# A streaming-encoder block on eight cores: rows of the second norm kept in bf16, and the second FF product started slab by slab

## The chip, the cores and the metric

The kernel runs on the 8 NeuronCores of one Trainium2 chip. Each core computes one batch element of 2048 tokens by 1024 channels; the cores exchange nothing. The metric is the device time in microseconds of the slowest core.

## The reference

One layer, for each batch element, with `SEQ` 2048, `D_MODEL` 1024, `D_FF` 4096:

```
mod = silu(c) @ ada_w + ada_b                  # sh_m sc_m gt_m sh_f sc_f gt_f
h = rmsnorm(x, mix_pre_g) * (1 + sc_m) + sh_m
y = mixer(h)                                   # [pooling | retention], gated, then @ w_out
x = x + gt_m * rmsnorm(y, mix_post_g)          # this is x1

h = rmsnorm(x, ffn_pre_g) * (1 + sc_f) + sh_f  # the second norm
y = square(relu(h @ w_ff1)) @ w_ff2
x = x + gt_f * rmsnorm(y, ffn_post_g)
```

## The kernel before

The tokens are 16 tiles of 128, in 4 blocks of 4 tiles. Each engine runs a program written out by hand (`pe_program`, `act_program`, `dve_program`, `pool_program`, `sp_program`); the order on an engine is the order of the code, and engines wait for one another on counting semaphores. SP issues the loads and stores of tiles, GpSimd (POOL) issues the weight loads, each of which reads f32 from HBM and lands as 1 MB of bf16.

Up to 270 us: first norm, transposes, projections, retention. Then comes the mixer stage, four blocks of eight channel groups `dc`. TensorE computes gates and branches in `half_unit` (lines 732 and 743), ScalarE takes the sigmoid (990), VectorE multiplies and merges (1292, 1304). In blocks 1 to 3, behind every second `dc`, `w_out` (810) makes y for a tile of the block before, in bank 6. From y, `y_front` on ScalarE (1016) makes the sum of squares, `y_power` on GpSimd (384, 388) the root, `y_back` on VectorE (1357, 1361) computes `tmp` and adds it into `xs`, of which there are two buffers: that is x1. SP stores x1 to HBM (`x1d`, 329) and loads the next x tile (324) when the buffer is free.

The second norm needs of each x1 tile: a square with sum on ScalarE (`f_front`, 1020), a power on GpSimd, a scaling to bf16 on VectorE (`f_back`, 1366, makes `xn`), 8 transposes on TensorE (597) and an evacuation to `h2T` (or `h2E` for block 0), shared between ScalarE (1027) and VectorE. Before, x1 tiles 0 to 3 are loaded back into `stE` during block 2 of the mixer stage, and their transposes run in block 3. Tiles 4 to 15 are loaded back into `xs` in the FF stage (`prep`, 355), between the uses of `xs` for the residual.

The FF stage has four blocks. `ff1(b)` (851) makes 32 units of 128x512, in banks 4 and 5 in turn; ScalarE does the ReLU (1074) into `relu_sc`, VectorE squares it into `hidden` (1398). In block 0 the last four `w_out` (tiles 12 to 15) stand behind units 4, 10, 16 and 22. `ff2` (887) makes y of one tile from all 32 units, over eight weight slabs in the order 0, 2, 4, 1, 3, 6, 5, 7; for tiles 0 and 1, `ff2_pair` (871) goes slab by slab over both tiles. Banks 0 to 3 hold these y tiles; the y chain is as in the mixer stage, and SP stores the result. The buffers of the weights `w1` and `w2` lie over space that the mixer stage uses, so GpSimd issues their loads (513, 516) one after another, each behind its wait. `relu_sc[0]` lies over `xn[0]` and `xn[1]`; `w2[6]` lies over the 8 KB from `MB + 16 KB`.

Of the kernel before, what the change touches and what calls it, by code (L numbers as in the profile page):

```python
# [55 lines left out]
class Queue:  # L56
# [21 lines left out]
    "pool_t pool_rs pool_xn pool_tree pool_q pool_k pool_n pool_nb pool_y pool_f scr0 scr1 coef0 coef1 stE "  # L78
# [5 lines left out]
def build():  # L84
# [20 lines left out]
    x1_d = nc.dram_tensor("x1d", [S_TOK, D], F32, kind="Internal").ap()  # L105
    scr_d = nc.dram_tensor("scr", [2, D], F32, kind="Internal").ap()

    es = contextlib.ExitStack()
    with es:
# [72 lines left out]
        stE = at("stE", MB + 16 * KB, [128, D], F32)  # L182
        xnE = [at(f"xnE{i}", MB + 20 * KB + i * 2 * KB, [128, D], BF16) for i in range(2)]
# [34 lines left out]
        XN0 = [xn[0], xn[1], xnE[0], xnE[1]]  # L218
        W2ORDER = (0, 2, 4, 1, 3, 6, 5, 7)

        YF = (4, 10, 16, 22)

# [43 lines left out]
        XS_LD, XS_ST, XS_WHO = {}, {}, {}  # L266
        ld, st_, last = [0, 0], [0, 0], [None, None]
        for key in ([("m", t) for t in range(NT)]
                    + [k_ for b in range(NB) for k_ in (
                        ([("p", b + 1, 0), ("p", b + 1, 1)] if b < 3 else []) + [("f", b * 4)]  # L270
                        + ([("p", b + 1, 2)] if b < 3 else []) + [("f", b * 4 + 1)]
                        + ([("p", b + 1, 3)] if b < 3 else []) + [("f", b * 4 + 2), ("f", b * 4 + 3)])]):
            s_ = key[-1] % 2
            XS_WHO[key] = last[s_]
            XS_ST[key] = st_[s_]
            ld[s_] += 1
            XS_LD[key] = ld[s_]
            if key[0] != "p":
                st_[s_] += 1
            last[s_] = key  # L280

        def pn(b, tl):

            return b * 4 + tl + 1


        def sp_program(eng):
# [20 lines left out]
            def slot_free(key):  # L308
                s_ = key[-1] % 2
                before = XS_WHO[key]  # L310
                if before is None:
                    q.wait_ge(sem["pool_q" if s_ == 0 else "pool_k"], NT)
                elif before[0] == "p":
                    q.wait_ge(sem["dve_xn"], pn(before[1], before[2]))
                else:
                    q.wait_ge(sem[f"xo{s_}"], 16 * XS_ST[key])

            def res_load(key, src):
                t = key[1]
                slot_free(key)  # L320
                if key[0] == "f":
                    q.wait_ge(sem["xo0"], 16 * 8)
                    q.wait_ge(sem["xo1"], 16 * 8)
                eng.dma_start(out=xs[t % 2][:], in_=src[t * 128:(t + 1) * 128, :]).then_inc(sem[f"xs{t % 2}"], 16)

            def res_store(key, dst):
                t = key[1]
                q.wait_ge(sem["dve_y"], t + 1 + (NT if key[0] == "f" else 0))
                eng.dma_start(out=dst[t * 128:(t + 1) * 128, :], in_=xs[t % 2][:]).then_inc(sem[f"xo{t % 2}"], 16)

            def residual(key, src, dst):
                res_load(key, src)
                res_store(key, dst)

            def early(tl):

                q.wait_ge(sem[f"xo{tl % 2}"], 16 * (tl // 2 + 1))
                if tl:
                    q.wait_ge(sem["dve_xn"], tl)
                eng.dma_start(out=stE[:], in_=x1_d[tl * 128:(tl + 1) * 128, :]).then_inc(sem["stE"], 16)  # L340

            res_load(("m", 0), x_d)
# [7 lines left out]
            def prep(b, tl):  # L350
                t = b * 4 + tl
                s_ = tl % 2
                slot_free(("p", b, tl))
                q.wait_ge(sem[f"xo{s_}"], 16 * (t // 2 + 1))
                eng.dma_start(out=xs[s_][:], in_=x1_d[t * 128:(t + 1) * 128, :]).then_inc(sem[f"xs{s_}"], 16)

            for b in range(NB):
                nxt = b + 1 < NB
                if nxt:
                    prep(b + 1, 0)  # L360
                    prep(b + 1, 1)
                residual(("f", b * 4), x1_d, out_d)
                if nxt:
                    prep(b + 1, 2)
                residual(("f", b * 4 + 1), x1_d, out_d)
                if nxt:
                    prep(b + 1, 3)
                residual(("f", b * 4 + 2), x1_d, out_d)
                residual(("f", b * 4 + 3), x1_d, out_d)
            for s_ in range(2):  # L370
                q.wait_ge(sem[f"xo{s_}"], 16 * 16)


        def pool_program(eng):
# [161 lines left out]
            for b in range(NB):  # L536
                for dc in range(8):
                    if b == 2 and dc % 2 == 0:
                        f_power(dc // 2)
                    if b and dc % 2:  # L540
                        y_power(b * 4 - 4 + dc // 2)
# [11 lines left out]
            w1_load(6)  # L553
            for tl in range(4):
                y_power(12 + tl)
                if tl == 0:
# [6 lines left out]
                elif tl == 2:  # L563
                    q.wait_ge(sem["pe_h2"], 4)
                    w2_load(6)
# [4 lines left out]
            for b in range(NB):  # L570
                nxt = b + 1 < NB
                if nxt:
                    f_power(b * 4 + 4)
                    f_power(b * 4 + 5)
                for tl in range(4):
                    y_power(NT + b * 4 + tl)
                    if nxt and tl < 2:
                        f_power(b * 4 + 6 + tl)


        def pe_program(eng):
# [232 lines left out]
            def early_back(tl):  # L814

                q.wait_ge(sem["dve_xn"], tl + 1)
                q.wait_ge(sem["dve_ytmp"], 8 + tl)
                transposes(psb(6), XN0[tl], 8).then_inc(sem["pe_h2"], 1)

            for b in range(NB):  # L820
                for dc in range(8):
# [4 lines left out]
                    if b == 3 and dc % 2 == 0:  # L826
                        early_back(dc // 2)
                    if b and dc % 2:
# [6 lines left out]
                        if b == 3:  # L835
# [3 lines left out]
            def ff1(b):  # L839
                h_t = h2E if b == 0 else h2T[b % 2]  # L840
                q.wait_ge(sem["dve_h2"], b * 4 + 4)
                for f in range(32):
# [5 lines left out]
                    else:  # L848
                        q.wait_ge(sem["dve_e"], last_unit_on(4 + n) + 1)
                    for k in range(8):  # L850
# [26 lines left out]
            def ff2(b, tl):  # L877
                t = b * 4 + tl
                yb = (t % 2) * 2
                q.wait_ge(sem["dve_hid"], b * 32 + 32)  # L880
                q.wait_ge(sem["dve_ytmp"], NT + t - 1)
                for half in range(2):
                    n = 0
                    for s_ in W2ORDER:
                        q.wait_ge(sem[f"w2_{s_}"], 16)
                        for f in range(s_ * 4, s_ * 4 + 4):
                            ins = eng.matmul(ps[:, yb + half, :], lhsT=hidden[:, f, tl * 128:(tl + 1) * 128],  # L887
                                             rhs=w2[s_][:, f % 4, half * 512:(half + 1) * 512], start=n == 0, stop=n == 31)
                            n += 1
                ins.then_inc(sem["pe_y"], 1)  # L890

            def h2_back(b, tl):
                t = b * 4 + tl
                q.wait_ge(sem["dve_xn"], pn(b, tl))
# [3 lines left out]
            for b in range(NB):  # L898
                ff1(b)
                for tl in range(4):  # L900
# [5 lines left out]
                    if b < 3 and tl < 2:  # L906
                        h2_back(b + 1, tl)
                    elif b < 3 and tl == 2:
                        h2_back(b + 1, 2)
                        h2_back(b + 1, 3)  # L910


        def act_program(eng):
# [105 lines left out]
            def f_front(n, src, dst, c0):  # L1019
                eng.activation(out=dst[:], in_=src[:], func=AF.Square,  # L1020
                               accum_out=stat[:, c0:c0 + 1]).then_inc(sem["act_fsq"], 1)
# [9 lines left out]
            for b in range(NB):  # L1031
                for dc in range(8):
                    for g in range(2):
                        m = b * 16 + dc * 2 + g
                        if m >= 4:
                            gate_esc(m)
                    if b == 2 and dc % 2 == 0:
                        tl = dc // 2
                        q.wait_ge(sem["stE"], 16 * (tl + 1))
                        f_front(tl, stE, XN0[tl], (4 + tl) * 3)  # L1040
                    if b == 3 and dc % 2 == 0:
# [6 lines left out]

            def prep_front(b, tl):
                s_ = tl % 2  # L1050
                q.wait_ge(sem[f"xs{s_}"], 16 * XS_LD[("p", b, tl)])

                if b == 1:
                    q.wait_ge(sem["dve_hid"], 32)
                q.wait_ge(sem["pe_h2"], b * 4 + tl - 1)
                f_front(b * 4 + tl, xs[s_], xn[s_], (4 + tl) * 3)
# [7 lines left out]
            for b in range(NB):  # L1064
                nxt = b + 1 < NB
                if b == 1:

                    q.wait_ge(sem["dve_ytmp"], NT)
                for f in range(32):
# [8 lines left out]
                if nxt:  # L1078
                    prep_front(b + 1, 0)
                    prep_front(b + 1, 1)  # L1080
                y_front(NT + b * 4, 0, 24)
# [401 lines left out]
```

## Time and profile before

| | before |
|---|---|
| time, median of 2 runs | 983.79 us (980.79 to 986.79) |
| the profiled execution | 980.12 us |
| its span, slowest core | 978.5 us |
| TensorE busy | 871.3 us (89%) |
| VectorE busy | 424.3 us (43%) |
| ScalarE busy | 303.4 us (31%) |
| GpSimd busy | 228.6 us (23%) |
| chain that ended last, TensorE's share | 73% |
| mean granted TensorE clock, both dies | 0.974, 0.976 |

The span is from the first to the last instruction of a core. Busy time of TensorE is modelled from pipelined matmuls. A wait is idle time of an engine, put down to the instruction that ended it; the engine is named first, then what it waited for. In the FF stage TensorE runs 128x512 matmuls nearly back to back at 0.216 us each.

### The profile page before, as it was taken

What the parts mean: (1) busy time and instruction counts of PE and PEld (TensorE: products, weight loads), DVE (VectorE), ACT (ScalarE), POOL (GpSimd) and SP (SyncE); (2) the same over time, 40 slices, a digit from 0 to 9 for tenths busy, and PEclk for the clock granted to TensorE, in tenths of its full rate; (3) what the DMA queues carried; (4) which work ended last, traced back from release to release, by engine and by line L of the source; (5) the groups of instructions that cost most, each with busy time, mean ns of one, the idle gap of its engine ahead of it and who ended that gap; (6) DMA issues with size and microseconds to landing.
All of it is one profiled execution on the core that took longest, in us unless ns stands there. A gap on an engine that the chain in (4) does not pass through costs nothing.

```text
span 978.5 us, 13792 instructions; the slowest of 8 cores (971.5 to 978.5 us)
## 1 busy us (share of the span) xinstructions
PE 871.3 (89%) x4834; PEld 420.3 (43%) x4834; DVE 424.3 (43%) x742; ACT 303.4 (31%) x574; POOL 228.6 (23%) x328
## 2 busy tenths in 40 slices
PE   0557879999589999999999985999999999999996
PEld 0423335555344444444444442444444444444442
DVE  3424957777443454546544313344143332343122
ACT  3233225566522223433333203133122332133100
POOL 5885566766310002110211001000010000000000
PEclk9989979999899999999999997999999999999998
DMA  9998049957657328752299943300231001310021
GB/s 174 212 215 152 1 50 163 160 68 87 86 78 153 72 98 137 196 114 101 55 181 197 200 97 110 108 1 5 83 107 66 1 22 65 109 44 0 1 86 65
DMA packets 52595, 95.91 MB, mean 98 GB/s; under 512 B 2720, under 2 KB 34736, under 8 KB 52528
## 3 DMA queue, kind: packets, MB, share of 16 engines
q0 software_dynamic: 37664, 43.13, 32.4%
q1 hardware_dynamic: 14864, 51.91, 15.8%
q8 instruction: 40, 0.66, 0.3%
q14 instruction: 27, 0.22, 0.1%
HBM read 121.36 MB, written 16.79 MB: 141 GB/s over the span
## 4 chain that ended last, share of the span: by engine, by line
PE 73%; DMA 8%; DVE 6%; POOL 6%; issue 5%; ACT 1%; POOLq 0%; SPq 0%; DVEq 0%; ACTq 0%
PE ps L851 23%; PE ps L887 16%; PE ps L732 11%; PE ps L653 8%; PE ps L810 6%; PE ps L743 5%; POOL xnb L403 3%; DMA w<-w_ff 3%; DMA xs<-x1d 2%; PE ps L597 2%; DMA out<-xs 1%; DMA cf<-cf 1%; POOL srs L388 1%; DVE hT L1161 1%; DMA wbr_s<-w_br 1%
## 5 line engine op out<-in xcount | busy, mean ns | idle before, releaser
L887 PE MATMUL ps<-w,hidden 128*128 128x512 bf16 x896 | 197.9, 383 | 7.1 <-DVE hidden L1398 5.4
L851 PE MATMUL ps<-h2T,w 128*128 128x512 bf16 x768 | 166.2, 379 | 0.0
L384 POOL TENSOR_SCALAR stat<-stat 128x1 f32<-128x1 f32 x48 | 10.2, 213 | 589.0 <-ACT junk L1016 379.6
L887 PEld LDWEIGHTS ps<-w,hidden 128*128 128x128 bf16 x896 | 87.8, 99 | 113.9 <-issue 12.4
L1398 DVE TENSOR_TENSOR hidden<-relu 128x512 bf16<-128x512 f32 x128 | 87.8, 691 | 104.9 <-ACT relu L1074 104.9
L1074 ACT ACTIVATE relu<-ps 128x512 f32<-128x512 f32 x128 | 76.4, 597 | 140.4 <-PE ps L851 127.0
L851 PEld LDWEIGHTS ps<-h2T,w 128*128 128x128 bf16 x768 | 75.1, 98 | 90.6 <-issue 0.5
L1016 ACT ACTIVATE junk<-ps 128x1024 bf16<-128x1024 f32 x32 | 32.7, 1022 | 196.2 <-PE ps L887 124.2
L1357 DVE SCALAR_TENSOR_TENSOR tmp<-ps,stat,coef_f 128x1024 f32<-128x1024 f32 x16 | 20.5, 1283 | 141.6 <-POOL stat L388 141.6
L990 ACT ACTIVATE esc<-ps,cc 128x512 f32<-128x512 f32 x64 | 43.6, 687 | 85.9 <-PE ps L732 85.9
L1292 DVE TENSOR_TENSOR esc<-esc,ps 128x512 f32<-128x512 f32 x64 | 42.7, 683 | 43.6 <-PE ps L743 43.6
L732 PE MATMUL ps<-hT,gate_sg 128*128 128x512 bf16 x256 | 60.5, 379 | 0.5 <-DVE esc L1292 0.5
L732 PE MATMUL ps<-hT,gate 128*128 128x512 bf16 x256 | 60.6, 379 | 0.0
L810 PE MATMUL ps<-wo,mergedT 128*128 128x512 bf16 x256 | 57.9, 379 | 0.0
L851 PE MATMUL ps<-h2T_early,w 128*128 128x512 bf16 x256 | 56.1, 379 | 0.0
L597 PE MATMUL ps<-cb,xnb 128*128 128x128 bf16 x128 | 11.9, 247 | 47.2 <-POOL xnb L403 47.1
L403 POOL TENSOR_SCALAR xnb<-xr,srs 128x1024 bf16<-128x1024 f32 x16 | 47.0, 2940 | 4.5 <-POOL srs L388 4.2
L1357 DVE SCALAR_TENSOR_TENSOR tmp<-ps,stat,coef_m 128x1024 f32<-128x1024 f32 x16 | 20.5, 1283 | 63.6 <-POOL stat L388 63.6
L743 PE MATMUL ps<-retoutT,wbr_s 128*128 128x512 bf16 x128 | 33.7, 387 | 10.1 <-DMA wbr_s<-w_br 10.1
L1361 DVE TENSOR_TENSOR xs<-xs,tmp 128x1024 f32<-128x1024 f32 x32 | 39.2, 1225 | 5.9 <-DVE tmp L1357 5.9
L647 PE MATMUL ps<-hT,w_g 128*128 128x512 bf16 x128 | 30.5, 403 | 9.6 <-ACT sgT L946 9.6
L810 PEld LDWEIGHTS ps<-wo,mergedT 128*128 128x128 bf16 x256 | 25.1, 98 | 30.2
(174 smaller groups left out, 1064.2 us busy)
## 6 DMA issues: line engine op xcount, KB each, us to landing
w<-w_ff POOLq DMA_DIRECT2D x16, 1024.0 KB, 30.1
xs<-x1d SPq DMA_DIRECT2D x28, 512.0 KB, 4.2
xr<-x SPq DMA_DIRECT2D x16, 512.0 KB, 8.1
xs<-x SPq DMA_DIRECT2D x16, 512.0 KB, 4.4
x1d<-xs SPq DMA_DIRECT2D x16, 512.0 KB, 5.7
out<-xs SPq DMA_DIRECT2D x16, 512.0 KB, 2.9
adaP<-ada_w POOLq DMA_DIRECT2D x4, 1024.0 KB, 35.4
w_u<-ada_w POOLq DMA_DIRECT2D x3, 1024.0 KB, 15.9
```

Of the source, the lines that this page charges most:

```text
L403: eng.tensor_scalar(out=xnb[t % 4][:], in0=xr[t % 4][:], scalar1=srs[:, t:t + 1], scalar2=None, op0=ALU.mult).then_inc(sem["pool_xn"], 1)
L653: ins = eng.matmul(ps[:, bank, :], lhsT=hT[:, t // 4, k, (t % 4) * 128:(t % 4 + 1) * 128], rhs=w_[:, k, :], start=k == 0, stop=k == 7)
L732: ins = eng.matmul(ps[:, gb, :], lhsT=gates_w[g][a_][:, k, off:off + 128], rhs=hT[:, b, k, :], start=k == 0, stop=k == 7)
L743: ins = eng.matmul(ps[:, rb, :], lhsT=w_[:, j * 2 + a_, off:off + 128], rhs=src[:, b, j, :], start=j == 0, stop=j == 3)
L810: ins = eng.matmul(ps[:, yb + half, :], lhsT=mergedT[:, b % 2, c, tl * 128:(tl + 1) * 128], rhs=wo_slab[half][:, c, :], start=c == 0, stop ...
L851: ins = eng.matmul(ps[:, 4 + f % 2, :], lhsT=w1[s_][:, k, fo:fo + 128], rhs=h_t[:, k, :], start=k == 0, stop=k == 7)
L887: ins = eng.matmul(ps[:, yb + half, :], lhsT=hidden[:, f, tl * 128:(tl + 1) * 128], rhs=w2[s_][:, f % 4, half * 512:(half + 1) * 512], sta ...
L990: eng.activation(out=esc[m % 4][:], in_=ps[:, BANKS[PAIR[m]][0], :], func=AF.Sigmoid, bias=cc[:, CC_BG + g * 8 + dc:CC_BG + g * 8 + dc + 1 ...
L1074: eng.activation(out=relu_sc[min(b, 1)][f % 2][:], in_=ps[:, 4 + f % 2, :], func=AF.Relu).then_inc(sem["act_relu"], 1)
L1292: eng.tensor_tensor(out=esc[m % 4][:], in0=esc[m % 4][:], in1=ps[:, BANKS[PAIR[m]][1], :], op=ALU.mult).then_inc(sem["dve_e"], 1)
L1357: eng.scalar_tensor_tensor(out=tmp[:], in0=ps2(bank), scalar=stat[:, c0 + 2:c0 + 3], in1=coef[:], op0=ALU.mult, op1=ALU.mult).then_inc(sem ...
L1398: eng.tensor_tensor(out=hidden[:, f, :], in0=relu_sc[min(b, 1)][f % 2][:], in1=relu_sc[min(b, 1)][f % 2][:], op=ALU.mult).then_inc(sem["dv ...
```

## The change

- Each x1 tile of the mixer stage is squared, scaled and made into a bf16 row right where it lies in `xs`, before that buffer is used again. `stE`, `early` and `prep` go. `ROWS[t]` says where a row lies: tiles 0 to 3 in four buffers `xnE`, 4 to 10 in `xn`, 11 to 15 in `xnE` again.
- Tiles 0 to 3 are transposed from there, one block earlier than before. Rows 4 to 15 are stored to HBM (`rows`, bf16) and loaded back into `xn` in the FF stage (`row_store`, `row_load`).
- The first ReLU of block 0 waits for rows 9 and 10 to be stored, the load of `w2[6]` for rows 14 and 15.
- `ff2_pair` and `ff2` wait for `hidden` slab by slab instead of for all 32 units. In block 0 tile 2 uses banks 4 and 5 and tile 3 banks 0 and 1.
- The last tile is squared, scaled, added and stored in two halves of 512 columns.

The core of the diff:

```diff
+        ROWS = [xnE[t] if t < 4 else xn[t % 2] if t < 11 else xnE[(t - 11) % 4] for t in range(NT)]
+        FF = (0, 7, 13, 19, 25)
...
+        def row_no(t):
+            return 16 * ((t - 4) // 2 + 1)
...
+            def row_store(t):
+                q.wait_ge(sem["dve_xn"], t + 1)
+                if t >= 6:
+                    q.wait_ge(sem[f"rs{t % 2}"], row_no(t - 2))
+                eng.dma_start(out=row_d[t * 128:(t + 1) * 128, :], in_=ROWS[t][:]).then_inc(sem[f"rs{t % 2}"], 16)
+
+            def row_load(b, tl):
+                t = b * 4 + tl
+                q.wait_ge(sem[f"rs{t % 2}"], row_no(14 + t % 2))
+                if t < 6:
+                    q.wait_ge(sem["dve_hid"], 32)
+                else:
+                    q.wait_ge(sem["pe_h2"], t - 1)
+                    q.wait_ge(sem[f"rl{t % 2}"], row_no(t - 2))
+                eng.dma_start(out=xn[t % 2][:], in_=row_d[t * 128:(t + 1) * 128, :]).then_inc(sem[f"rl{t % 2}"], 16)
+
+            res_load(0, x_d)
             for t in range(NT):
                 if t + 1 < NT:
-                    res_load(("m", t + 1), x_d)
-                if 3 <= t <= 6:
-                    early(t - 3)
-                res_store(("m", t), x1_d)
+                    res_load(t + 1, x_d)
+                res_store(t, x1_d)
+                if t >= 5:
+                    row_store(t - 1)
+            row_store(15)
...
             for tl in range(4):
                 y_power(12 + tl)
+                f_power(12 + tl)
...
-                elif tl == 2:
-                    q.wait_ge(sem["pe_h2"], 4)
-                    w2_load(6)
+            q.wait_ge(sem["rs0"], row_no(14))
+            q.wait_ge(sem["rs1"], row_no(15))
+            w2_load(6)
             q.wait_ge(sem["pe_y"], NT)
             w2_load(5)
             q.wait_ge(sem["pe_f1"], 32)
             w2_load(7)
...
-                q.wait_ge(sem["dve_hid"], 32)
                 q.wait_ge(sem["dve_ytmp"], NT)
                 for s_ in W2ORDER:
+                    q.wait_ge(sem["dve_hid"], 4 * s_ + 4)
                     q.wait_ge(sem[f"w2_{s_}"], 16)
...
+            def f_front(t):
+                q.wait_ge(sem["dve_y"], t + 1)
+                q.wait_ge(sem["act_ysq"], t + 1)
+                eng.activation(out=junk[:], in_=xs[t % 2][:], func=AF.Square,
+                               accum_out=stat[:, (4 + t % 4) * 3:(4 + t % 4) * 3 + 1]).then_inc(sem["act_fsq"], 1)
+                q.wait_ge(sem["act_fsq"], t + 1)
...
+                if b == 0:
+                    q.wait_ge(sem["rs1"], row_no(9))
+                    q.wait_ge(sem["rs0"], row_no(10))
                 for f in range(32):
```

How the instructions stand now at three places. ScalarE at the end of the mixer stage, before: `L1016` is the square of y of tile 11 (the sum of squares goes to `stat`), `L1074` are the first ReLUs of block 0.

```order
L1016 ACTIVATE junk_159,stat_58<-ps 128x1024 [waits pe_y,act_ysq]
L1074 ACTIVATE relu0_0_73<-ps 128x512 [waits pe_f1]
L1074 ACTIVATE relu0_1_74<-ps 128x512 [waits pe_f1]
L1074 ACTIVATE relu0_0_73<-ps 128x512 [waits pe_f1,dve_hid]
L1074 ACTIVATE relu0_1_74<-ps 128x512 [waits pe_f1,dve_hid]
```

The same place of ScalarE in the changed kernel, where `L1010` is the square of y, `L1063` the ReLU and `L1016` the square of the x1 tile:

```order
L1010 ACTIVATE junk_160,stat_58<-ps 128x1024 [waits pe_y]
L1063 ACTIVATE relu0_0_73<-ps 128x512 [waits rs1,rs0,pe_f1]
L1016 ACTIVATE junk_160,stat_58<-xs1_86 128x1024 [waits dve_y,act_ysq]
L1063 ACTIVATE relu0_1_74<-ps 128x512 [waits act_fsq,pe_f1]
L1063 ACTIVATE relu0_0_73<-ps 128x512 [waits pe_f1,dve_hid]
```

The first ReLU has gained the waits `rs1` and `rs0` (stores of rows), and the square of x1 tile 11 stands between the first two ReLUs.

SP at the last mixer tiles, before: the load of x tile 12, the store of x1 tile 11, and the two tiles behind them.

```order
L324 DMA xs0_85<-x 128x1024 [waits xo0]
L329 DMA x1d<-xs1_86 128x1024 [waits dve_y]
L324 DMA xs1_86<-x 128x1024 [waits xo1]
L329 DMA x1d<-xs0_85 128x1024 [waits dve_y]
L324 DMA xs0_85<-x 128x1024 [waits xo0]
```

SP at the same tiles in the changed kernel: `rows<-xn0_87` is the store of row 10, `rows<-xnE0_116` that of row 11.

```order
L301 DMA xs0_85<-x 128x1024 [waits dve_xn,xo0]
L306 DMA x1d<-xs1_86 128x1024 [waits dve_y]
L312 DMA rows<-xn0_87 128x1024 [waits rs0]
L301 DMA xs1_86<-x 128x1024 [waits dve_xn,xo1]
L306 DMA x1d<-xs0_85 128x1024 [waits dve_y]
L312 DMA rows<-xnE0_116 128x1024 [waits rs1]
```

The store of row 10 stands behind the store of x1 tile 11, and each x load now also waits for a scaled row (`dve_xn`).

GpSimd at the last weight loads of the second product, before (`L384` and `L388` are a power, for y):

```order
L516 DMA w2_3_153<-w_ff2 128x4x1024
L384 TENSOR_SCALAR stat_58<-stat_58 128x1 [waits act_ysq]
L388 TENSOR_TENSOR stat_58<-stat_58,cf_44 128x1 [waits pool_t]
L516 DMA w2_6_156<-w_ff2 128x4x1024 [waits pe_h2]
...
L516 DMA w2_5_155<-w_ff2 128x4x1024 [waits pe_y]
L516 DMA w2_7_157<-w_ff2 128x4x1024 [waits pe_f1]
```

GpSimd at the same place in the changed kernel (`L361` with `act_fsq` is a power for a row):

```order
L493 DMA w2_3_154<-w_ff2 128x4x1024
L361 TENSOR_SCALAR stat_58<-stat_58 128x1 [waits act_ysq]
L365 TENSOR_TENSOR stat_58<-stat_58,cf_44 128x1 [waits pool_t]
L361 TENSOR_SCALAR stat_58<-stat_58 128x1 [waits act_fsq]
...
L493 DMA w2_6_157<-w_ff2 128x4x1024 [waits rs0,rs1]
L493 DMA w2_5_156<-w_ff2 128x4x1024 [waits pe_y]
L493 DMA w2_7_158<-w_ff2 128x4x1024 [waits pe_f1]
```

All four powers of tiles 14 and 15 now stand ahead of the load of `w2_6`, which waits for the stores of the last rows, and the three last loads stand together.

## Rows read from the trace of the kernel before

**Rows 1.** TensorE in order of time, 545 to 632 us: start, length, what, [idle before].

```profile
551.96 24.33 PE L871 MATMUL ps<-w,hidden 128*128 128x512 bf16 x112 [1.90 <-DVE hidden L1398]
577.63 3.61 PE L871 MATMUL ps<-w,hidden 128*128 128x512 bf16 x16 [1.34 <-DMA w<-w_ff]
...
583.84 13.97 PE L887 MATMUL ps<-w,hidden 128*128 128x512 bf16 x64 [1.70 <-DVE tmp L1357]
...
608.72 1.01 PE L597 MATMUL ps<-cb,xn 128*128 128x128 bf16 x8 [10.46 <-DVE xn L1366]
609.53 15.06 PE L887 MATMUL ps<-w,hidden 128*128 128x512 bf16 x64
624.43 7.93 PE L851 MATMUL ps<-h2T,w 128*128 128x512 bf16 x36
```

**Rows 2.** The same view behind block 1, and one row behind block 2.

```profile
681.64 13.97 PE L887 MATMUL ps<-w,hidden 128*128 128x512 bf16 x64 [1.80 <-DVE hidden L1398]
...
726.94 0.61 PE L597 MATMUL ps<-cb,xn 128*128 128x128 bf16 x8 [2.35 <-DVE xn L1366]
727.38 15.66 PE L887 MATMUL ps<-w,hidden 128*128 128x512 bf16 x64
...
843.42 0.61 PE L597 MATMUL ps<-cb,xn 128*128 128x128 bf16 x8 [0.39 <-DVE xn L1366]
```

**Rows 3.** Waits of TensorE, 540 to 980 us: total us, times, longest.

```profile
PE ps L887 <- DVE hidden L1398: 5.4, 3, 1.8
```

**Rows 4.** Stretches of TensorE: length, busy (instructions), granted clock, DMA share, GB/s.

```profile
605.00:610.00 5.00, 1.28 (x10) 0.50 0.20 79
```

**Rows 5.** All engines in order of time, 476 to 500 us.

```profile
480.83 8.80 PE L851 MATMUL ps<-h2T_early,w 128*128 128x512 bf16 x40
...
482.81 0.60 ACT L1074 ACTIVATE relu<-ps 128x512 f32<-128x512 f32 x1 [0.56 <-PE ps L851]
...
486.22 0.32 SPq L329 DMA_DIRECT2D x1d<-xs  x1
```

**Rows 6.** SP's DMA issues, 270 to 980 us; last row: landing of all of line 329.

```profile
383.01 0.71 SPq L340 DMA_DIRECT2D stE<-x1d  x1
...
495.80 0.33 SPq L324 DMA_DIRECT2D xs<-x  x1
...
DMA to landing us min/median/max: 2.6/2.9/10.4
```

**Rows 7.** All engines in order of time, 392 to 402 us.

```profile
394.96 1.06 ACT L1020 ACTIVATE xn<-stE 128x1024 bf16<-128x1024 f32 x1 [8.01 <-DMA stE<-x1d]
...
397.26 0.75 DVE L1366 TENSOR_SCALAR xn<-stE,stat 128x1024 bf16<-128x1024 f32 x1 [8.24 <-POOL stat L388]
```

**Rows 8.** GpSimd's weight loads, 400 to 580 us; last row: count, median us to landing.

```profile
483.40 3.58 POOL L513 DMA_DIRECT2D w<-w_ff  x4
...
523.09 0.81 POOL L516 DMA_DIRECT2D w<-w_ff  x1
536.89 0.81 POOL L516 DMA_DIRECT2D w<-w_ff  x1
550.72 0.74 POOL L516 DMA_DIRECT2D w<-w_ff  x1 [13.01 <-PE ps L851]
...
w<-w_ff POOLq DMA_DIRECT2D x10, 1024.0 KB, 37.9
```

**Rows 9.** All engines in order of time, 960 to 980 us.

```profile
970.45 1.02 ACT L1016 ACTIVATE junk<-ps 128x1024 bf16<-128x1024 f32 x1 [12.70 <-PE ps L887]
```

**Rows 10.** The chain that ended last, in order of time: start, us, what.

```profile
534.52 15.55 PE ps L851 x72
```

**Rows 11.** GpSimd in order of time, 365 to 410 us.

```profile
370.42 0.94 POOL L513 DMA_DIRECT2D w<-w_ff  x1
371.36 1.50 POOL L516 DMA_DIRECT2D w<-w_ff  x2
```

**Rows 12.** Weight loads issued from 360 to 480 us: landing times.

```profile
DMA to landing us min/median/max: 13.2/19.2/29.2
```

More of the change, by code:

```diff
@@ L181, in build @@
         h2E = at("h2T_early", MB + 24 * KB, [128, 8, 512], BF16)
-        stE = at("stE", MB + 16 * KB, [128, D], F32)
-        xnE = [at(f"xnE{i}", MB + 20 * KB + i * 2 * KB, [128, D], BF16) for i in range(2)]
+        xnE = [at(f"xnE{i}", MB + 16 * KB + i * 2 * KB, [128, D], BF16) for i in range(4)]
         W1B = 78 * KB
@@ L318, in res_load @@
[L318 to L323, printed above, removed]
+            def res_load(n, src):
+                t = n % NT
+                if n < 2:
+                    q.wait_ge(sem["pool_q" if n == 0 else "pool_k"], NT)
+                elif n <= NT + 1:
+                    q.wait_ge(sem["dve_xn"], n - 1)
+                    q.wait_ge(sem[f"xo{n % 2}"], 16 * (n // 2))
+                else:
+                    q.wait_ge(sem[f"xo{n % 2}"], 16 * (n // 2))
@@ L370, in sp_program @@
-            for s_ in range(2):
-                q.wait_ge(sem[f"xo{s_}"], 16 * 16)
+                    res_load(t + 1, x_d)
[3 more added lines that the diff above has]
+            row_store(15)
+            res_load(NT, x1_d)
+            for b in range(NB):
+                for tl in range(4):
+                    n = NT + b * 4 + tl
+                    if tl < 2 and b < 3:
+                        row_load(b + 1, 2 * tl)
+                        row_load(b + 1, 2 * tl + 1)
+                    if n + 1 < 2 * NT:
+                        res_load(n + 1, x1_d)
+                    if n + 1 < 2 * NT:
+                        res_store(n, out_d)
@@ L374, in pool_program @@
+            for h in range(2):
+                q.wait_ge(sem["dve_y"], 2 * NT + h)
+                eng.dma_start(out=out_d[(NT - 1) * 128:NT * 128, h * 512:(h + 1) * 512], in_=xs[1][:, h * 512:(h + 1) * 512]
+                              ).then_inc(sem["xo1"], 16)
+            q.wait_ge(sem["xo0"], 16 * 16)
+            q.wait_ge(sem["xo1"], 16 * 17)
         def pool_program(eng):
@@ L537, in pool_program @@
                 for dc in range(8):
[L538 to L541, printed above, removed]
+                    t = b * 4 - 4 + dc // 2
+                    if dc % 2:
+                        if t >= 0:
+                            y_power(t)
+                    elif t >= 1:
+                        f_power(t - 1)
                 q.wait_ge(sem["pe_gate"], 16 * b + 16)
@@ L569, in pool_program @@
             w2_load(7)
[L570 to L578, printed above, removed]
+            for n in range(NT, 2 * NT - 1):
+                y_power(n)
+            q.wait_ge(sem["act_ysq"], 2 * NT)
+            eng.tensor_scalar(out=stat[:, 34:35], in0=stat[:, 33:34], scalar1=1.0 / D, scalar2=EPS, op0=ALU.mult, op1=ALU.add
+                              ).then_inc(sem["pool_t"], 1)
+            pt[0] += 1
+            q.wait_ge(sem["pool_t"], pt[0])
+            q.wait_ge(sem["act_ysq"], 2 * NT + 1)
+            eng.tensor_scalar(out=stat[:, 37:38], in0=stat[:, 36:37], scalar1=1.0 / D, scalar2=stat[:, 34:35], op0=ALU.mult,
+                              op1=ALU.add).then_inc(sem["pool_t"], 1)
+            pt[0] += 1
+            q.wait_ge(sem["pool_t"], pt[0])
+            eng.tensor_tensor(out=stat[:, 35:36], in0=stat[:, 37:38], in1=nh[:, 0:1], op=ALU.pow).then_inc(sem["pool_y"], 1)
         def pe_program(eng):
@@ L849, in ff1 @@
                         q.wait_ge(sem["dve_e"], last_unit_on(4 + n) + 1)
+                    if b == 1 and f == 0:
+                        q.wait_ge(sem["dve_ytmp"], NT + 3)
                     for k in range(8):
@@ L889, in ff2 @@
                             n += 1
+                    if t == NT - 1 and half == 0:
+                        ins.then_inc(sem["pe_yh"], 1)
                 ins.then_inc(sem["pe_y"], 1)
@@ L905, in pe_program @@
                         ff2(b, tl)
[L906 to L910, printed above, removed]
+                    if b < 3 and tl in ((0, 2) if b == 0 else (0, 1)):
+                        h2_back(b + 1, 2 if tl else 0)
+                        h2_back(b + 1, 3 if tl else 1)
         def act_program(eng):
@@ L1036, in act_program @@
                             gate_esc(m)
+                    if b and dc % 2 == 0 and b * 4 - 5 + dc // 2 >= 0:
+                        f_front(b * 4 - 5 + dc // 2)
                     if b == 2 and dc % 2 == 0:
[L1038 to L1041, printed above, removed]
                         tl = dc // 2
@@ L1375, in dve_program @@
                         merge(n)
+                    if b and dc % 2 == 0 and b * 4 - 5 + dc // 2 >= 0:
+                        f_back(b * 4 - 5 + dc // 2)
                     if b == 2 and dc % 2 == 0:
-                        f_back(dc // 2, stE, XN0[dc // 2])
-                    if b == 3 and dc % 2 == 0:
                         tl = dc // 2
@@ L1401, in dve_program @@
                         tl = YF.index(f)
[L1402 to L1414 removed]
+                        y_back(12 + tl, (tl % 2) * 2, coef_m, "coef0")
+                    if b == 0 and f in FF:
+                        f_back(11 + FF.index(f))
+                for tl in range(3 if b == 3 else 4):
+                    bank = (0, 2, 4, 0)[tl] if b == 0 else (tl % 2) * 2
+                    y_back(NT + b * 4 + tl, bank, coef_f, "coef1")
+                    if nxt and tl in ((0, 2) if b == 0 else (0, 1)):
+                        prep_back(b + 1, 2 if tl else 0)
+                        prep_back(b + 1, 3 if tl else 1)
+            y_last()
         with nc.Block() as block:
```

169 lines of the change are left out of this document (58 added, 111 removed).

## The prediction

> **What bounds the kernel now.** I read the page first: TensorE is busy for 89% of the span and carries 73% of the chain that ended last, so the question is where TensorE stands still, and for what. The chain in order of time is an unbroken row of matmuls from about 280 us on, broken at the FF blocks. So I next took TensorE's own instructions in order of time around each break. First break: at 550.1 TensorE has finished the first FF product of block 0 and waits 1.90 us for the last squared unit, then runs `ff2_pair` and waits 1.34 us for weight slab w2[7] [rows 1]. Then 1.70 us for `tmp`, and then 10.46 us for the normalised row `xn` of the next block, because each such row needs an x1 load, a square on ScalarE, a power on GpSimd and a scaling on VectorE, through the same two `xs` buffers that the residual uses. Block 1 of the first product starts only at 624.4 [rows 1]. The later blocks repeat this in small: 1.80 us for the squared unit and 2.35 us for `xn` after block 1, 0.39 us for `xn` after block 2 [rows 2], and three waits on the squared unit of 5.4 us in all [rows 3]. A wait also costs clock: after the 10.46 us the granted clock is 0.50, which is the 1.2 GHz level [rows 4]; after 2.35 us 64 matmuls take 15.66 us instead of 13.97 [rows 2]. All this idle time together is some 22 us plus 3 us of clock: that is what the change can win.
>
> **What the change takes away.** (a) The wait for the last squared unit: products begin with slab 0, squared long before. 1.8 us in each of three blocks [rows 3]. In block 0 the 1.90 us only moves to the wait for w2[7], see below. (b) The `xn` waits: rows are 256 KB loads issued a block ahead, so 10.46, 2.35 and 0.39 us go. The 1.68 us of clock (15.66 - 13.98) behind the second goes too. (c) The 1.70 us for `tmp`: tile 2 goes to banks 4 and 5, which need only the last ReLU. (d) The tail: the square is over 512 columns (about 0.6 us, as the ReLU of 512 takes, [rows 5]) instead of 1.02, the last store is 256 KB instead of 512; but VectorE now has four small operations where it had two. Net I take 0.4 us of the 8 us between the last square's start at 970.45 and the end of the span at 978.5 [rows 9], bounds 0 and 1.5.
>
> **What it adds in the mixer stage.** From tile 0 on ScalarE squares every x1 tile, GpSimd takes a power, VectorE scales it: from the start of the square to the end of the scaled row is 3.1 us in the trace [rows 7]. TensorE's rhythm is 13.8 us for a tile, and the y chain of a tile ends 5.4 us behind its `w_out` (480.8 to 486.2, [rows 5]). In block 2 the row chain now stands ahead of the evacuation of the transposes, for which `w_out` waits: 5.4 + 3.1 = 8.5 us, plus about 1 us for five small VectorE operations, is 9.5, and TensorE is there after four half units and the transposes, at about 10.8. So I cost it at nothing, and its cover is 1.3 us; without the cover it costs the overhang four times. The four 512 KB loads into `stE` go, twelve 256 KB stores come.
>
> **The wait that it adds ahead of the first FF product.** ReLU's buffers in block 0 lie over `xn[0]` and `xn[1]`. So ScalarE's first ReLU now waits until rows 9 and 10 are stored. Row 10 was ready long before, but SP issues its store behind the x1 store of tile 11, and that one waits for the y chain of tile 11. In the trace that store is issued at 486.22, while the first ReLU starts at 482.81 [rows 5]. So this wait can't be hidden at all; its smallest size is a quiet store, 2.6 us [rows 6]: 486.6 + 2.6 = 489.2. But it is not quiet there: GpSimd issues four 1 MB w1 loads at 483.40 [rows 8], and the x1 store of 486.22 holds back the load of 495.80, which waits for it: 9.6 us [rows 6]. Row 10 stands right behind it in the same queue. The nearest pair of two in a row under three weight loads: `stE` issued at 383.01, its square starts at 394.96, 11.9 us [rows 6, 7]. So row 10 lands between 489.2 and 498.6; I take 497.6, near the loaded pair. ReLU 0 ends at 498.2. TensorE has two banks for this product and stands from 484.4 (480.8 plus two units of 1.73 us, and the gap) until 498.2: **13.7 us** (bounds 5.4 and 15). Behind on ScalarE are all 32 ReLUs, behind those the squares and so GpSimd's loads. After so long a wait the clock falls as in rows 4; 15.06 against 13.97 for the next 64 matmuls plus the slow transposes makes 1.5 us. The first product then ends at 550.1 + 15.2 = 565.3.
>
> The Trainium skill ("DMA: Bandwidth & Descriptors", section "Anatomy of one DMA — SWDGE (gpsimd) path") puts a DMA from GpSimd at 2.0 us plus bytes over 436 GB/s. For 256 KB that is an estimate of 2.6 us by that page. It agrees with the quiet store and not with the one at 486.22; by it the sum would be that of the first rival.
>
> **The weights of the second product.** In the trace ten loads of 1 MB are issued from 483.40 to 550.72 and the last has landed at 577.6, so 94.2 / 10 = 9.4 us each: this queue is never empty [rows 1, 8]. Now w2[6] waits for row 15 to be stored (its space is that of the rows), with w2[5] and w2[7] behind it on GpSimd; they were issued at 523.1, 536.9 and 550.7 [rows 8]. Row 15: unit 25 ends three units behind the product of tile 15, 534.5 + 5.2 = 539.7 [rows 10], ReLU and square start by 540.8, row ready at 543.9, all moved by 15.2: 559.1. Its store is quiet, since the seven loads ahead end at 483.4 + 7 x 9.4 = 549.2: landed at 562.4. Three loads together from idle: those of 370.4 to 372.1 [rows 11] land up to 29.2 us after issue [rows 12], 30.9 us after the first. So w2[7] lands at **593.3** (by 9.4 us each it would be 590.6). TensorE alone would need it at 565.3 + 7 x 3.46 = 589.5. The pair ends at 593.3 + 3.5 = 596.8.
>
> **The sum.** From there 32 transposes (0.44 us for 8 at full clock, 726.94 to 727.38 less the overlap, so 1.8 us) [rows 2] and two products of 13.8: block 1 starts at 626.2, against 624.4: **+1.8**. Block 1: -1.8 - 2.35 - 1.7 = **-5.8**. Block 2: -1.8 - 0.4 = **-2.2**. Block 3: **-1.8**. Tail: **-0.4**. Together -8.4. The profiled execution took 980.1 us, the two timed ones 980.8 and 986.8, median 983.8: the profile is their fast end. 980.1 - 8.4 = 971.7; I say 972.
>
> **Rivals.**
> *The stores land quickly* (0.27). ReLU 0 waits to 489.2, 5.4 us, and the clock holds. Row 15 is ready at 549.3, stored by 552.4, w2[7] lands between 580.6 and 583.3, the pair ends between 584.1 and 586.8: 10 to 13 us better than my case, 959 to 962. For it: a row is half a tile, and the quiet stores take 2.6 to 2.9 us [rows 6]. Against it: the 9.6 us measured at this very place. "Queues, rings and completion order" of the same page of the Trainium skill says that each DMA engine takes turns between the queues it has work for, so a small store need not stand behind 4 MB; no row here shows it doing so.
> *The last weights come late* (0.09), the case that ends slower than before. Each us that w2[7] lands beyond 593.3 is a us at the end, since nothing else is left to compute. It decides from 8.4 us on, three loads in 39.3 instead of 30.9 us. For it: row 15's store could take the loaded 9.6 instead of 2.9, and the ten loads took 37.9 us in the median from issue to landing [rows 8]. Against: those stood in a full queue, these don't. With 12 us more it is 984.
> *The mixer stage stalls in block 2* (0.07): its cover of 1.3 us is exceeded by 1 us or so at each of four tiles, or an x tile comes late: 975 to 980.
> *My case* has 0.57.
>
> **The numbers.** Faster by over 2% needs under 960.5 beside the profiled execution: about half of the first rival, and part of my case if the timed runs differ in level: 0.20. Slower by over 2% needs 1000: 0.03. Within 2% (about what a measurement of this kernel can tell from no change): 0.77. The range is 959 to 983.
>
> **What would show it.** After: the first ReLU of block 0 starts near 497 and its wait names a store of `rows`; TensorE has a gap of 13 to 14 us near 484 and a low clock behind it; w2[6], w2[5] issued together near 562; a wait of some us for w2[7] in `ff2_pair`; no wait on `xn`, and none on `hidden` behind a first product. If the gap near 484 is under 7 us, the loaded store was the wrong row to lean on. If w2[7] is waited for by over 10 us, the slower rival holds. If the tile rhythm in block 2 exceeds 14.3 us, the third.

## The result, and the profile after

The changed kernel takes 969.7 us (median of 11 runs), the kernel before 980.8 us beside it (10 runs). The ratio is 0.9881, 95% interval 0.9861 to 0.9900: 1.2% faster, within the 2% that was called no change. The profiled executions, 980.1 and 971.5 us, differ by 8.6 us; the sum in the prediction gave 8.4. In some executions, of any kernel, the cores of one half of the chip are granted a lower clock and the time is longer; the ratios here leave these out, so that the first experiment below rests on two executions of four.

The page of the changed kernel: span, TensorE's busy time, granted clock in 40 slices.

```profile
span 970.0 us, 13887 instructions; the slowest of 8 cores (961.7 to 970.0 us)
...
PE 873.0 (90%) x4834; PEld 420.5 (43%) x4834; DVE 424.2 (44%) x744; ACT 304.3 (31%) x576; POOL 231.3 (24%) x329
...
PEclk9988979999979999999969999999999999999999
```

One slice shows a clock of 6 tenths: it is the stretch from 485 to 509 us. The waits of TensorE from 270 to 980 us are now these four (total us, times, longest):

```profile
PE ps L839 <- ACT relu L1063: 14.0, 1, 14.0
PE ps L729 <- DMA wbr_s<-w_br: 8.4, 1, 8.4
PE ps L583 <- ACT onb L960: 2.3, 1, 2.3
PE ps L718 <- DVE esc L1280: 0.2, 1, 0.2
```

The last three stand between 271 and 280 us, in the first units of the mixer stage; the kernel before has the two longer ones too (10.1 and 2.1 us). Every wait of the FF stage of before (on `hidden`, `tmp`, `xn` and w2[7], [rows 1, 2, 3]) is gone on this core. The first is new. All engines in order of time there, which answers to [rows 5]:

```profile
477.76 0.75 DVE L1372 TENSOR_SCALAR xn<-xs,stat 128x1024 bf16<-128x1024 f32 x1 [0.92 <-POOL stat L365]
...
483.40 3.62 PE L839 MATMUL ps<-h2T_early,w 128*128 128x512 bf16 x16
...
485.91 3.58 POOL L490 DMA_DIRECT2D w<-w_ff  x4
...
488.74 0.32 SPq L306 DMA_DIRECT2D x1d<-xs  x1
489.15 1.91 SPq L312 DMA_DIRECT2D rows<-xn  x1
500.23 0.60 ACT L1063 ACTIVATE relu<-ps 128x512 f32<-128x512 f32 x1 [15.45 <-DMA rows<-xn]
...
500.97 8.01 PE L839 MATMUL ps<-h2T_early,w 128*128 128x512 bf16 x24 [13.95 <-ACT relu L1063]
```

Row 10 is ready at 478.5 (L1372 is the scaling that makes it). Its store is issued at 489.15, behind the x1 store of tile 11, and the first ReLU, which waits for it, runs at 500.23. The chain of work gives the store 10.94 us. TensorE stands for 13.95 us; over the eight cores of this execution it is 11.4 to 14.9 us. What it costs in clock (stretch, length; busy time of TensorE, of its weight loads, of VectorE, ScalarE and GpSimd; then granted clock, DMA share, GB/s):

```profile
490.00:500.00 10.00, 0.00 (x0) 0.00 (x0) 0.00 (x0) 0.00 (x0) 0.00 (x0) 0.50 1.11 192
500.00:505.00 5.00, 4.03 (x10) 1.46 (x11) 2.04 (x3) 2.54 (x5) 0.75 (x2) 0.50 1.10 140
505.00:510.00 5.00, 5.00 (x21) 2.11 (x20) 1.56 (x3) 1.48 (x3) 0.00 (x0) 0.86 1.06 159
```

Here 24 matmuls take 8.01 us; the same view gives 24 of them 5.34 us at the full clock (first experiment below). TensorE in order of time at the second product, which answers to [rows 1]:

```profile
569.71 27.79 PE L859 MATMUL ps<-w,hidden 128*128 128x512 bf16 x128
597.34 1.06 PE L583 MATMUL ps<-cb,xn 128*128 128x128 bf16 x16
598.23 13.98 PE L880 MATMUL ps<-w,hidden 128*128 128x512 bf16 x64
612.04 1.06 PE L583 MATMUL ps<-cb,xn 128*128 128x128 bf16 x16
612.94 13.98 PE L880 MATMUL ps<-w,hidden 128*128 128x512 bf16 x64
626.75 13.54 PE L839 MATMUL ps<-h2T,w 128*128 128x512 bf16 x62
```

No idle time stands between 569.7 and the end of the last product. GpSimd's weight loads in this stretch:

```profile
535.09 1.85 POOL L493 DMA_DIRECT2D w<-w_ff  x2
566.69 1.56 POOL L493 DMA_DIRECT2D w<-w_ff  x2 [3.78 <-DMA rows<-xnE]
570.53 0.74 POOL L493 DMA_DIRECT2D w<-w_ff  x1 [2.28 <-PE ps L839]
```

The landing times of the last three, from issue (loads issued from 550 us on):

```profile
DMA to landing us min/median/max: 12.2/18.8/20.8
```

The stretch ahead of them (as above, the last figures are clock, DMA share and GB/s):

```profile
555.00:560.00 5.00, 5.00 (x25) 2.29 (x24) 2.97 (x3) 1.49 (x4) 0.73 (x2) 1.00 0.00 2
```

As forecast the queue had run empty (DMA share 0.00 at 555 to 560), w2[6] and w2[5] are issued together behind the store of row 15, and w2[7] behind the last unit. It has landed by 570.5 + 20.8 = 591.3; TensorE wants it at 569.7 + 7 x 3.46 = 593.9. One of the eight cores waits 0.3 us for a slab here, the others not at all.

Counted from the start of the first FF product (480.8 before, 483.4 after), block 1 starts 143.6 us later before and 143.35 after. The chain of work of the changed kernel shows the three later blocks (start, us, what):

```profile
626.91 55.25 PE ps L839 x256
...
739.21 55.25 PE ps L839 x256
...
851.50 55.25 PE ps L839 x256
906.75 55.27 PE ps L880 x256
```

Blocks 1 and 2 now take 112.3 us each, where the chain of before gave 118.45 and 114.8; block 3 takes 110.5 for 112.5. So the whole of the gain lies in blocks 1 to 3: block 0 wins 15 us at the second product and loses 17 at the first.

### The profile page after: what moved, and what is told of

It reads as the page before. It is cut to its first block, busy times and chain, and to the rows that moved or that the text cites. A ratio compares the mean times of both kernels' runs of the same rounds, so it can differ in the third digit from the quotient of the medians.

```text
span 970.0 us, 13887 instructions; the slowest of 8 cores (961.7 to 970.0 us)
## 1 busy us (share of the span) xinstructions
PE 873.0 (90%) x4834; PEld 420.5 (43%) x4834; DVE 424.2 (44%) x744; ACT 304.3 (31%) x576; POOL 231.3 (24%) x329
## 4 chain that ended last, share of the span: by engine, by line
PE 80%; POOL 7%; DVE 5%; issue 4%; DMA 4%; ACT 0%; SPq 0%; POOLq 0%; DVEq 0%; ACTq 0%
PE ps L839 23%; PE ps L880 20%; PE ps L718 11%; PE ps L639 7%; PE ps L729 6%; PE ps L796 6%; POOL xnb L380 3%; PE ps L859 3%; PE ps L583 2%; DMA cf<-cf 1%; POOL srs L365 1%; DMA rows<-xn 1%; PE ps L619 1%; DMA wbr_s<-w_br 1%; PE ps L577 1%
## 5 line engine op out<-in xcount | busy, mean ns | idle before, releaser
L880 PE MATMUL ps<-w,hidden 128*128 128x512 bf16 x896 | 194.9, 379 | 0.0
L361 POOL TENSOR_SCALAR stat<-stat 128x1 f32<-128x1 f32 x47 | 13.4, 285 | 569.0 <-ACT junk L1010 490.8
L1063 ACT ACTIVATE relu<-ps 128x512 f32<-128x512 f32 x128 | 76.4, 597 | 152.8 <-PE ps L839 124.3
L1010 ACT ACTIVATE junk<-ps 128x1024 bf16<-128x1024 f32 x31 | 31.8, 1025 | 239.3 <-PE ps L880 159.0
L839 PE MATMUL ps<-h2T_early,w 128*128 128x512 bf16 x256 | 59.4, 391 | 14.0 <-ACT relu L1063 14.0
L839 PEld LDWEIGHTS ps<-h2T_early,w 128*128 128x128 bf16 x256 | 25.2, 100 | 47.3 <-issue 20.1
```

The lines of the kernel that those rows point to most:

```text
L839: ins = eng.matmul(ps[:, 4 + f % 2, :], lhsT=w1[s_][:, k, fo:fo + 128], rhs=h_t[:, k, :], start=k == 0, stop=k == 7)
L1063: eng.activation(out=relu_sc[min(b, 1)][f % 2][:], in_=ps[:, 4 + f % 2, :], func=AF.Relu).then_inc(sem["act_relu"], 1)
```

## Experiments

**Rows first, on SP.** The store of a row goes ahead of the x1 store of the next tile.

```diff
                 if t + 1 < NT:
                     res_load(t + 1, x_d)
-                res_store(t, x1_d)
                 if t >= 5:
                     row_store(t - 1)
+                res_store(t, x1_d)
```

> The changed kernel with SP issuing each row's store ahead of the x1 store of the next tile, nothing else. My theory: the 13.95 us gap of TensorE near 487 us is the store of row 10, late because SP queues it behind the x1 store of tile 11 and because it then shares the DMA engines with four w1 loads. Row 10 is ready at 478.5 us, so its store is issued there and has landed before the first ReLU: the gap goes (under 1 us) and with it some 3 us of low clock. Then the last weights come too late: ten weight loads from 485.9 us at 9.4 us each end at 580 us, TensorE wants w2[7] at 576.8, so a wait of 3 to 10 us for it appears in ff2_pair. Net 7 to 13 us faster than the changed kernel, 956 to 963 us. Rival (the ReLU waits for something else than the place of the store in SP's queue, or the store is slow wherever it stands): the gap stays above 8 us and the time stays within 2 us of 970.

Measured: ratio to before 0.9786 (0.9759 to 0.9813), some 959 us. This is 1% faster than the changed kernel, from the rows' place in SP's order. TensorE in order of time:

```profile
482.82 5.34 PE L839 MATMUL ps<-h2T_early,w 128*128 128x512 bf16 x24
490.55 3.61 PE L839 MATMUL ps<-h2T_early,w 128*128 128x512 bf16 x16 [2.38 <-ACT relu L1063]
...
554.89 20.88 PE L859 MATMUL ps<-w,hidden 128*128 128x512 bf16 x96
576.11 3.61 PE L859 MATMUL ps<-w,hidden 128*128 128x512 bf16 x16 [0.34 <-DMA w<-w_ff]
581.10 3.61 PE L859 MATMUL ps<-w,hidden 128*128 128x512 bf16 x16 [1.38 <-DMA w<-w_ff]
```

The gap of 14 us is gone, and its cause is shown: the place of the store. Under it lay a second, smaller one of 2.38 us that I had not expected. All engines at that place:

```profile
488.15 0.32 SPq L306 DMA_DIRECT2D x1d<-xs  x1
488.51 1.06 ACT L1016 ACTIVATE junk<-xs 128x1024 bf16<-128x1024 f32 x1 [3.11 <-DVE xs L1349]
...
489.80 1.09 ACT L1063 ACTIVATE relu<-ps 128x512 f32<-128x512 f32 x2
```

The second ReLU stands behind the square of x1 tile 11, which waits for the y chain of that tile. And the last weights are waited for: 1.7 us in the rows above, 0 to 3.7 over the eight cores, where 3 to 10 was expected. Three loads issued from 555.6 on landed by 581.

**Weights behind row 10, on GpSimd.** SP's order stays.

```diff
+            q.wait_ge(sem["rs0"], row_no(10))
             w1_load(3)
             w1_load(4)
             w1_load(5)
```

> The changed kernel with GpSimd waiting for row 10 to be stored before it issues the w1 loads 3 to 6; SP's order is left. It tells how much of the gap is the place in SP's queue and how much is the load of the DMA engines. If the engines' load makes the store slow: it now takes about 3 us instead of 10.9, and the gap shrinks from 14 to 5.5 to 6.5 us, the four w1 loads are issued near 492 instead of 486, and w2[7] may be waited for by 1 to 4 us; in all 3 to 9 us faster than the changed kernel, 961 to 967. If the store is slow on its own (half-size rows, or standing behind the x1 store): the gap stays at 12 us or more and the time at 968 to 972.

Measured: 0.9841 (0.9820 to 0.9862), 964.9 us. TensorE, then GpSimd:

```profile
492.02 7.29 PE L840 MATMUL ps<-h2T_early,w 128*128 128x512 bf16 x24 [5.91 <-ACT relu L1064]
```

```profile
491.83 3.58 POOL L490 DMA_DIRECT2D w<-w_ff  x4 [6.92 <-DMA rows<-xn]
```

With the four weight loads held back the gap is 5.9 us on the slowest core and 5.9 to 6.3 on the others. So of the 14 us some 8 are the four weight loads that share the engines with the store, and 6 are its place behind the y chain. The 5.9 us cost clock as well: 24 matmuls take 7.29 us. The last weights, whose loads now start 6 us later, are waited for by 3.2 us on this core.

**The slab waits alone,** on the kernel before: `hidden` is waited for slab by slab, the rest is untouched.

```diff
-                q.wait_ge(sem["dve_hid"], b * 32 + 32)
                 q.wait_ge(sem["dve_ytmp"], NT + t - 1)
...
                         q.wait_ge(sem[f"w2_{s_}"], 16)
+                        q.wait_ge(sem["dve_hid"], b * 32 + 4 * s_ + 4)
```

> The kernel before with only one part of the change: ff2_pair and ff2 wait for hidden slab by slab. Theory: the waits of 1.80 us on the squared unit go in blocks 1, 2 and 3 (-5.4 us); in block 0 the 1.90 us moves to the wait for w2[7], which grows from 1.34 to 3.2 us. The xn waits of 10.5 and 2.4 us depend on ScalarE, GpSimd and VectorE and may keep their ends, which gives part back in blocks 0 and 1. So 3 to 5.5 us faster than before, 975 to 978. Rival (a moved start is given back wholly by the next xn wait): under 2 us.

Measured: 0.9914 (0.9888 to 0.9940), 972.3 us: by the ratio 8.4 us, more than the 3 to 5.5 expected. TensorE:

```profile
554.74 27.79 PE L871 MATMUL ps<-w,hidden 128*128 128x512 bf16 x128
...
608.42 1.01 PE L597 MATMUL ps<-cb,xn 128*128 128x128 bf16 x8 [8.87 <-DVE xn L1366]
```

In block 0 nothing hid the 1.9 us: w2[7] was not waited for, its load landed 20.3 us after issue, not 26.8. The wait for it in [rows 1] was that of one core; the seven others of the same execution of before have none, and their w2[7] landed 20.4 to 23.5 us after issue. The `xn` waits behind blocks 1 and 2 were 0.9 us in place of 2.7 in this execution; whether the slab waits made them shorter or the x1 loads happened to land sooner, these runs do not tell.

**The slab waits undone,** in the changed kernel.

```diff
                 yb = 4 if t == 2 else (0 if t == 3 else (t % 2) * 2)
+                q.wait_ge(sem["dve_hid"], b * 32 + 32)
```

The same wait stands in `ff2_pair`.

> The changed kernel with that part undone: ff2_pair and ff2 wait for all 32 squared units again. Theory: waits of 1.8 us come back in blocks 1, 2 and 3 and of 1.9 us in block 0 (w2[7] is not waited for in the changed kernel, so nothing hides it): 7.2 us slower than the changed kernel, 977. Rival (block 0's wait is hidden in the wait for w2[7]): 5.4 us slower, 975.

Measured: 0.9978 (0.9967 to 0.9989), 977.9 us: over the changed kernel by 8.1 us in the medians and 9.5 in the ratios, where 7.2 was expected. Its waits of TensorE:

```profile
PE ps L839 <- ACT relu L1064: 13.3, 1, 13.3
...
PE ps L881 <- DVE hidden L1405: 5.4, 3, 1.8
PE ps L859 <- DVE hidden L1405: 1.9, 1, 1.9
```

7.3 us of waits are back. So this run is also the change without its slab waits (rows, banks and the halved tail together): it removes 13 us of `xn` waits, 1.7 for `tmp` and 3 us of low clock, adds 13.3 us of wait and its clock, and nets 0.2%, some 2 us. Both experiments agree: most of the 1.2% comes from the slab waits, a few lines of the change, and the rows nearly pay for themselves with the gap that they open.

**The square of tile 11 later.** On top of the first experiment:

```diff
-        FF = (0, 7, 13, 19, 25)
+        FF = (3, 7, 13, 19, 25)
```

> The row store stays ahead of the x1 store (as in e1_row_store_first) and the square of x1 tile 11 moves on ScalarE, with its scaling on VectorE, from behind ReLU 0 to behind ReLU 3. My theory on the 2.38 us of TensorE that the run e1_row_store_first still had at 488 us: ReLU 1 stood behind this square, which waits for the y chain of tile 11. Then that wait goes (under 0.5 us). What it gives at the end depends on the last weights: if w2[7] waits for the store of row 15 in full DMA queues, its wait in ff2_pair grows from 1.7 to 2 to 4 us and takes part back. 0 to 2.4 us faster than e1_row_store_first: 956 to 959. Rival (ReLU 1 waits for something else): the 2.4 us stay.

Measured: 0.9762 (0.9734 to 0.9789), 957.9 us. It is the lowest time here of a kernel that computes the reference, but its interval overlaps those of the first and the next experiment, so the times do not tell these three apart. TensorE:

```profile
481.78 8.80 PE L839 MATMUL ps<-h2T_early,w 128*128 128x512 bf16 x40
...
573.26 3.61 PE L859 MATMUL ps<-w,hidden 128*128 128x512 bf16 x16 [1.07 <-DMA w<-w_ff]
578.76 3.61 PE L859 MATMUL ps<-w,hidden 128*128 128x512 bf16 x16 [1.89 <-DMA w<-w_ff]
```

The first product starts without a break, so the cause of the 2.38 us is shown: the place of the square. Part of what is won is given back to the weights, for which this core now waits 3.0 us (the slowest core of the first experiment 1.7) and all eight cores 0.5 to 3.1. The matmuls stand in the order of the slabs, 16 for each, so the two waits are for w2[5] and w2[7].

**w2[5] ahead of w2[6].** On top of the last:

```diff
-        W2ORDER = (0, 2, 4, 1, 3, 6, 5, 7)
+        W2ORDER = (0, 2, 4, 1, 3, 5, 6, 7)
...
                 y_power(12 + tl)
+                if tl == 3:
+                    q.wait_ge(sem["pe_y"], NT)
+                    w2_load(5)
                 f_power(12 + tl)
...
             w2_load(6)
-            q.wait_ge(sem["pe_y"], NT)
-            w2_load(5)
```

> As e5_square11_later, and w2[5] is loaded ahead of w2[6] (right behind the power of y of tile 15) and used ahead of it, so that the queue of weight loads does not run empty while GpSimd waits for rows 14 and 15 to be stored. Theory: the wait for w2[7] in ff2_pair is a wait for three loads of some 8.4 us each behind the store of row 15; with two of them it goes, to under 1 us. 3 to 5 us faster than e1_row_store_first, 953.5 to 956. Rival (the DMA engines are the bound, ten loads at 9.4 us each whatever their order): w2[7] lands near 579 as before and the wait stays at 2 us or more, 956 to 958.

Measured: 0.9769 (0.9740 to 0.9797), 959.0 us; my theory fell. Weight loads of the slowest core, then its waits:

```profile
539.54 0.81 POOL L493 DMA_DIRECT2D w<-w_ff  x1
554.76 1.55 POOL L493 DMA_DIRECT2D w<-w_ff  x2 [8.69 <-DMA rows<-xnE]
```

```profile
PE ps L860 <- DMA w<-w_ff: 5.3, 3, 2.6
```

On this core w2[5] was issued 15 us ahead of the two others and took 33.2 us to land, and w2[7] came no sooner: TensorE's wait for it ends at 582.8, 97 us after the first of the ten loads was issued at 485.8. It is 94 us in the last experiment (484.3 to 578.6). Six of the eight cores wait, 2.3 to 5.3 us; on the two others the waits are gone and the last load lands 91 us after the first issue. Why these two differ is open. So on most cores it is not the order of the loads that sets this time, as the rival said.

**A quarter of w2[7].** On top of the kernel with the square later. Only the first 128 of the 512 rows of the slab are loaded and used four times, so the kernel no longer computes the reference; its instructions stay, but for the size of this load.

```diff
-            w2_load(7)
+            eng.dma_start(out=w2[7][:, 0:1, :], in_=wff2_d[7 * 512:7 * 512 + 128, :].rearrange("(c p) n -> p c n", p=128)
+                          ).then_inc(sem["w2_7"], 16)
...
-                                                 rhs=w2[s_][:, f % 4, half * 512:(half + 1) * 512],
+                                                 rhs=w2[s_][:, f % 4 if s_ < 7 else 0, half * 512:(half + 1) * 512],
```

> As e5_square11_later, but of weight slab w2[7] only the first 128 of 512 rows are loaded, and the second product uses them four times in that slab: the load of 2 MB from HBM becomes 0.5 MB, all matmuls stay (this part of the computation is changed). It asks whether the last waits of TensorE in ff2_pair are a matter of bytes. Theory (the DMA engines are the bound of this stretch, ten loads at 9.4 to 9.7 us each whatever their order): the last load lands some 6 to 7 us earlier, so the wait for w2[7] goes on all cores; the wait for w2[6] or w2[5] of about 1 us may stay; 1 to 2.5 us faster than e5_square11_later, 955.5 to 957. Rival (the wait is for the store of row 15 and the fixed time of a load behind it, not for bytes): a wait of 1.5 us or more stays and the time stays at 957 to 959.

Measured: 0.9744 (0.9713 to 0.9775), 955.4 us. Landing of the last three loads on the slowest core:

```profile
DMA to landing us min/median/max: 14.9/20.1/20.6
```

Its wait of TensorE from 400 to 620 us:

```profile
PE ps L860 <- DMA w<-w_ff: 3.2, 2, 2.5
```

The last landing is at 17.9 to 20.6 us over the cores, against 22.4 to 24.9 with the whole slab: some 4 us sooner, where 6 to 7 was expected. The wait for w2[7] itself is gone on all eight cores, each of which has one of 0.5 to 2.5 us with the whole slab: that wait is one for bytes. On four cores 0.3 to 3.2 us stay, for w2[6] and w2[5] ahead of it, up to 2.5 us for one slab and more than the 1 us expected; what sets these is not shown. With an interval of 0.6% the 2 us between the two kernels are not shown by the times.

## Why the prediction was right

*The wait ahead of the first product.* Forecast 13.7 us, measured 13.95 on the slowest core and 11.4 to 14.9 over all. The mechanism is shown from both sides: moving the store takes the gap away, and keeping weight loads away from it leaves 5.9 us (the lower bound was 5.4). The choice between the bounds was right because it leaned on the loaded rows at this very place [rows 6] and not on the quiet ones. The formula of the Trainium skill ("DMA: Bandwidth & Descriptors", section "Anatomy of one DMA — SWDGE (gpsimd) path") is for DMAs that GpSimd issues, and its 2.6 us for 256 KB is an estimate. It is near the quiet case only: the transfers of rows on this core took 2.1 us at the least and 3.3 in the median, and this store 10.94. The quiet 2.6 us that the prediction set beside it [rows 6] was that of a 512 KB store.

*The clock behind it.* This term was mis-sized: "makes 1.5 us". The first product ended 17.1 us later, so clock and slips cost 3.1 us, 2.7 of them in the first 24 matmuls. I had taken one wait [rows 1, 4] as the price.

*The last weights.* Also mis-sized. I forecast 30.9 us for three loads and 3.8 us of waiting. They took 24.6 us, 23.2 to 27.0 over the cores, and seven cores did not wait. The three loads that I leaned on [rows 11, 12] stood with loads and stores of tiles around them; that this is why they took longer was not tried. Two numbers that the prediction read for this queue, the wait of 1.34 us [rows 1] and the 94.2 us for ten loads, are the highest of the eight cores of before; the others have no wait and 87.8 to 90.9 us. The two misses go opposite ways, 1.9 us too little for the first product and 3.8 too much for the weights: the pair ended 113.9 us behind the start of the first product, forecast 116.0. Block 1 started 0.25 us sooner than before, forecast 1.8 later.

*Blocks 1 to 3.* Forecast -5.8, -2.2 and -1.8, measured -6.15, -2.5 and -2.0: all waits went, with the clock behind the second `xn` wait.

*The mixer stage.* Forecast at nothing. From the first product with `w_out` to the first FF product it took 157.2 us, before 157.8. The third rival is out. Six cores of before even had a wait of 0.4 to 2.0 us for VectorE's multiply in block 2, behind the place where ScalarE waits 8 us for the load into `stE` [rows 7], and no core of the changed kernel has it; that this load is its cause is read from the order there and not tried. I had not counted it as a gain.

*The tail.* Forecast -0.4. The last square starts 7.84 us before the end instead of 8.05 [rows 9], so -0.2:

```profile
962.16 0.60 ACT L1080 ACTIVATE junk<-ps 128x512 bf16<-128x512 f32 x1 [6.22 <-PE ps L880]
```

*The sum.* The steps above give -0.25 - 6.15 - 2.5 - 2.0 - 0.2 = -11.1 us from the first FF product on. The slowest core of after reached it 2.6 us later than that of before, for reasons ahead of the change: `w_out` first runs at 321.6 to 325.1 us on the cores of before and at 320.2 to 326.8 on those of after. Hence 8.5 us between the two spans, and 11.1 between the medians. That the forecast of 8.4 us met the 8.6 of the profiled pair so closely is therefore luck in part: the steps were forecast 2.7 us too small, mostly in block 0, and the profiled core of after reached the first FF product 2.6 us late. The forecast of a time within 2% of before does not hang on this. The "some 22 us" of idle time ahead of the sum is 23.5 when its rows are added; the sum does not use it.

The first rival (stores land quickly, 959 to 962) did not come, and the experiment that holds the weight loads back shows what it would have been: 5.9 us of gap for its 5.4, but 964.9 us, as the clock did not hold (2.0 us in 24 matmuls) and the last weights were waited for. The second (last weights late) did not come, though the kernels without the gap have it in small.

## What to carry to other kernels

A wait for a store that frees a buffer is priced by what the queue does at that moment: look where the store stands in its queue and what is issued beside it, for here 256 KB took 11 us. A row that has been ready for 10 us should not be queued behind one that isn't; moving one line was worth 9 us here, where the whole change was worth 12. Try the parts of a change by themselves: here a few moved waits gave 8 of the 12 us. When the first wait of a chain is taken away, read what stands right behind it on the same engine, and what the next resource (here ten weight loads in a row) can give at the new pace. Read a wait on several cores before it enters a sum.

## What was not expected of the hardware

The clock that a wait costs is not ordered by its length. In these executions 10.5 us of waiting cost the next 64 matmuls 1.1 us [rows 1] and the 8 transposes ahead of them 0.4, 13.95 us cost the next 24 matmuls 2.7 us, and 5.9 us cost them 2.0. The wait of 2.38 us cost nothing (16 matmuls in 3.61 us), while the one of 2.35 us in [rows 2] cost 1.7. And the ten weight loads take 88 to 98 us from first issue to last landing in the kernels where no long gap holds them back (87.8 to 94.1 over the cores of before, 91.7 to 94.4 with the square later, 91.1 to 98.1 with w2[5] ahead). Each reads 2.1 MB of f32 from HBM, so by estimate 214 to 239 GB/s for a core while eight cores do the same and tiles move beside them.
